# Norms handed over tile by tile, and the last expert block added on chip, in a two-layer hybrid decoder step

## The diff under test

Three norms (layer 0's first, the one before the dense layer, the one before the router) signal each tile as it is scaled, and TensorE waits for one tile at a time: its loops over the eight tiles of features start with the first. Before the dense layer ScalarE now copies the high part of each tile while VectorE scales the next one and subtracts, and the first unit of 48 products goes tile by tile over both halves. In the last expert block VectorE works out the softmax weights and two weighted one-hot matrices early on (`last_weights`), TensorE turns them and the residual `xT` between the last units, and GpSimd gathers the rows of the other eleven blocks, once the eleventh is stored; the rows of the twelfth are set to zero in the scratch. VectorE weighs these gathered rows. The twelfth block's result is copied from PSUM to `y_e`, by ScalarE and VectorE one half each, multiplied by the turned weights (`f_mm`, six float32 products of up to 128x512) and added; it is no longer stored. The buffers of the gathered rows move out of the ring of weights. The tables that number the semaphores' stages, which change along with it, are left out of the diff.

```diff
@@ -422,7 +422,7 @@
         top[0] = kept
         urow = area(P, 3, D)
-        area(P, 2 * D)
+        tail = area(P, 2 * D)
         xhi = area(P, UHIGH, USIZE, base=arena_r)
@@ -458,8 +458,10 @@
         y_e = memT.rearrange("p k n -> p (k n)")[:, 0:D]
         gain_row = memT.rearrange("p k n -> p (k n)")[:, D:2 * D]
-        y_a = ring[:, 0, 0:3 * D].rearrange("p (i d) -> p i d", i=3)
-        y_b = ring[:, 1, 0:3 * D].rearrange("p (i d) -> p i d", i=3)
+        y_a = urow
+        y_b = [tail[:, 0:D], tail[:, D:2 * D], mem_all[:, 1024:1024 + D]]
+        zeros = tail[:, 0:D]
+        w_last, w_part, w_turned = oneh, eq[:, 0, :, :], eq[:, 1, :, :]
         y_o = ring[:, 2, 0:3 * D].rearrange("p (i d) -> p i d", i=3)
@@ -648,13 +650,22 @@
             return m
-        def gate_up(mm, signal, j, low):
+        def gate_up(pe, mm, signal, j, low):
             c0 = (j % 2) * P
-            for u in range(2):
-                m = split_mm(mm, bank[2 * (j % 2) + u][:, 0:NT], KT,
-                             lambda k: (whi[:, j % 2, u * KT + k, :], low[:, u * KT + k, c0:c0 + P]),
-                             lambda k: (uh[:, k, :], uT_r[:, k, :]))
+            if j == 0:
+                for k in range(KT):
+                    pe.wait_ge(S("u_low"), k + 1)
+                    for u in range(2):
+                        out, w_h, w_l = bank[u][:, 0:NT], whi[:, 0, u * KT + k, :], low[:, u * KT + k, c0:c0 + P]
+                        mm(out, w_h, uh[:, k, :], k == 0, False)
+                        mm(out, w_h, uT_r[:, k, :], False, False)
+                        m = mm(out, w_l, uh[:, k, :], False, k == KT - 1)
+            else:
+                for u in range(2):
+                    m = split_mm(mm, bank[2 * (j % 2) + u][:, 0:NT], KT,
+                                 lambda k: (whi[:, j % 2, u * KT + k, :], low[:, u * KT + k, c0:c0 + P]),
+                                 lambda k: (uh[:, k, :], uT_r[:, k, :]))
             m.then_inc(S(signal[0]), signal[1])
@@ -983,7 +994,7 @@
             norm(3, NT)
             mem_project(mm, w, 1, 1)
-            pe.wait_ge(S("nrm_out"), 4)
+            pe.wait_ge(S("nrm_out"), 2)
             w = got("gxb")
@@ -1263,10 +1274,11 @@
             pe.wait_ge(S("ld_wr"), 16)
-            pe.wait_ge(S("nrm_out"), 5)
             for i in range(3):
                 a, z = P * i, min(P * i + P, NT)
                 for k in range(KT):
+                    if i == 0:
+                        pe.wait_ge(*done("u4", k + 1))
                     m = mm(bank[2][0:z - a, NE * i:NE * i + NE], uT[:, k, a:z], wr[:, k, :], k == 0, k == KT - 1)
@@ -1310,6 +1322,19 @@
                     m = tr(bank[6 + g % 2][:, P * t:P * t + P], h_e[:, P * (first + t):P * (first + t) + P], P)
                 m.then_inc(S("m_tr"), 1)
+
+            x_bank = ((2, 3), (6, 7), (1, 0))
+
+            def turn_tokens(e, i):
+
+                rows = P if i < 2 else TS
+                if i == 1:
+                    pe.wait_ge(S("m_tl"), e * GUJ + GUJ)
+                if i == 2:
+                    pe.wait_ge(*done("f_wt"))
+                for k in range(KT):
+                    m = tr(bank[x_bank[i][k // 4]][0:rows, P * (k % 4):P * (k % 4) + P], xT[:, k, P * i:P * i + rows], P)
+                m.then_inc(S("xr_mm"), 1)
@@ -1357,6 +1382,15 @@
                         pe.wait_ge(S("ld_u"), 16 * e + 16)
                         turn_block()
+                    if c == 18 and not more:
+                        pe.wait_ge(*done("m_si", e * GUJ + GUJ))
+                        pe.wait_ge(*done("f_w"))
+                        for i in range(3):
+                            rows = P if i < 2 else TS
+                            m = tr(bank[0][:, P * i:P * i + rows], w_last[0:rows, i, :], rows)
+                        m.then_inc(S("wt_mm"), 1)
+                    if c in (18, 20, 21) and not more:
+                        turn_tokens(e, (18, 20, 21).index(c))
@@ -1368,9 +1402,10 @@
             for i in range(3):
                 rows = P if i < 2 else TS
-                for k in range(KT):
-                    m = tr(bank[(0, 2, 6)[i] + k // 4][0:rows, P * (k % 4):P * (k % 4) + P], xT[:, k, P * i:P * i + rows], P)
-                m.then_inc(S("xr_mm"), 1)
+                pe.wait_ge(*done(f"f_acc{i}"))
+                for half in range(2):
+                    pe.wait_ge(*done(f"f_ye{half}"))
+                    mm(bank[x_bank[i][half]][0:rows, :], w_turned[:, i, 0:rows], y_e[:, 512 * half:512 * half + 512]).then_inc(S("f_mm"), 1)
@@ -1897,7 +1932,7 @@
                 low_part(2, 0)
-            norm(4, xT[:, :, :], NT, uT[:, :, :], FFN1, while_summing, squared=True)
+            norm(4, xT[:, :, :], NT, uT[:, :, :], FFN1, while_summing, squared=True, each="u4")
             low_part(3, 0)
@@ -1953,9 +1988,25 @@
                                 hT_e[:, 0, first:first + n, :].rearrange("p k n -> p (k n)"), ALU.subtract).then_inc(S("m_tl"), 1)
+            def last_weights():
+
+                dve.wait_ge(*done("rt_e"))
+                link(V.tensor_tensor(slot2, one2, bc(E_, 1, 2), ALU.mult))
+                link(V.tensor_reduce(w2s, slot2, AX.X, ALU.add))
+                link(V.tensor_tensor(ws1, w2s[:, 0, :], w2s[:, 1, :], ALU.add))
+                link(V.reciprocal(ws1, ws1))
+                link(V.tensor_tensor(w2s, w2s, bc(ws1, 1, 2), ALU.mult))
+                link(V.tensor_scalar(slots, slots, -float(P * (BLOCKS - 1)), None, ALU.add))
+                for r, out in enumerate((w_last, w_part)):
+                    for i in range(3):
+                        link(V.tensor_scalar(out[:, i, :], C("count"), slots[:, r, i:i + 1], w2s[:, r, i:i + 1], ALU.is_equal, ALU.mult))
+                link(V.tensor_tensor(w_last, w_last, w_part, ALU.add), "f_w")
+
             def block_of(e, more):
                 for c in range(1, UNITS + 1):
+                    if c == 2 and not more:
+                        last_weights()
                     if c in (8, 16):
@@ -1978,12 +2029,7 @@
-            dve.wait_ge(*done("rt_e"))
-            link(V.tensor_tensor(slot2, one2, bc(E_, 1, 2), ALU.mult))
-            link(V.tensor_reduce(w2s, slot2, AX.X, ALU.add))
-            link(V.tensor_tensor(ws1, w2s[:, 0, :], w2s[:, 1, :], ALU.add))
-            link(V.reciprocal(ws1, ws1))
-            link(V.tensor_tensor(w2s, w2s, bc(ws1, 1, 2), ALU.mult))
+            x_bank = ((2, 3), (6, 7), (1, 0))
@@ -1992,9 +2038,17 @@
                 for half in range(2):
                     a = y_a[0:rows, i, 512 * half:512 * half + 512]
-                    link(V.scalar_tensor_tensor(a, a, w2s[0:rows, 0, i:i + 1], bank[(0, 2, 6)[i] + half][0:rows, :], ALU.mult, ALU.add))
-                link(V.scalar_tensor_tensor(y_a[0:rows, i, :], y_b[0:rows, i, :], w2s[0:rows, 1, i:i + 1], y_a[0:rows, i, :],
+                    link(V.scalar_tensor_tensor(a, a, w2s[0:rows, 0, i:i + 1], bank[x_bank[i][half]][0:rows, :], ALU.mult, ALU.add))
+                link(V.scalar_tensor_tensor(y_a[0:rows, i, :], y_b[i][0:rows, :], w2s[0:rows, 1, i:i + 1], y_a[0:rows, i, :],
                                             ALU.mult, ALU.add), f"f_acc{i}")
+
+            def last_y(i):
+
+                rows = P if i < 2 else TS
+                for half in range(2):
+                    a = y_a[0:rows, i, 512 * half:512 * half + 512]
+                    dve.wait_ge(*done("f_mm", 2 * i + half + 1))
+                    link(V.tensor_tensor(a, a, bank[x_bank[i][half]][0:rows, :], ALU.add), f"f_s{i}" if half else None)
@@ -2007,13 +2061,16 @@
                                             ALU.mult, ALU.mult), f"f_y{i}")
-            weigh_y(0)
+            for i in range(3):
+                weigh_y(i)
+            dve.wait_ge(*done("m_pe", BLOCKS * UNITS))
+            dve.wait_ge(S("m_st"), 16 * BLOCKS)
+            link(V.tensor_copy(y_e[:, 512:D], bank[5][:, :]), "f_ye1")
             dve.wait_ge(S("ld_gain"), 16)
-            weigh_y(1)
-            scale_y(0)
-            scale_y(1)
-            weigh_y(2)
-            scale_y(2)
+            for i in range(3):
+                last_y(i)
+            for i in range(3):
+                scale_y(i)
@@ -2149,7 +2206,13 @@
                     if c == 20 and more:
                         high_u(e + 2)
+                    if c == 19 and not more:
+                        act.wait_ge(*done("wt_mm"))
+                        link(f(w_turned.rearrange("p i m -> p (i m)")[:, 0:NT], bank[0][:, 0:NT], ACT.Copy), "f_wt")
                 act.wait_ge(S("m_st"), e * 16 + 16)
+                if not more:
+                    link(f(y_e[:, 0:512], bank[4][:, :], ACT.Copy), "f_ye0")
+                    return
                 for q in range(2):
@@ -2163,7 +2226,7 @@
                 rows = P if i < 2 else TS
-                act.wait_ge(*done(f"f_acc{i}"))
+                act.wait_ge(*done(f"f_s{i}"))
```

(66 more changed lines are left out.)

## The program it belongs to

```python
def rmsnorm(x, g):
    xf = x.astype(jnp.float32)
    return xf * lax.rsqrt(jnp.mean(xf * xf, axis=-1, keepdims=True) + RMS_EPS) * g.astype(jnp.float32)

def swiglu(u, w_gu, w_d):
    g, v = jnp.split(u @ w_gu, 2, axis=-1)
    return (jax.nn.silu(g) * v) @ w_d

def moe_swiglu(u, w_router, w_gu, w_d):
    logits = (u @ w_router).astype(jnp.float32)
    top_v, top_i = lax.top_k(logits, TOP_K)
    gates = jax.nn.softmax(top_v, axis=-1)
    comb = jnp.sum(jax.nn.one_hot(top_i, N_EXPERTS, dtype=jnp.float32) * gates[..., None], axis=-2)
    out = 0.0
    for e in range(N_EXPERTS):
        out = out + comb[..., e:e + 1] * swiglu(u, w_gu[e], w_d[e])
    return out

# per layer: x = x + mixer(rmsnorm(x, norm_mix[i])) ; then
#   layer 0: x = x + swiglu(rmsnorm(x, norm_ffn[0]), w_ffn_gu[0], w_ffn_d[0])
#   layer 1: x = x + moe_swiglu(rmsnorm(x, norm_ffn[1]), w_router[0], w_moe_gu[0], w_moe_d[0])
y_prompt = rmsnorm(xp, norm_final)
y_sample = rmsnorm(xs, norm_final)
```

## Where the time went without the edit

| | before |
|---|---|
| median of 3 runs, us | 1959.46 (1955.51 to 1961.95) |
| the profiled execution's own time, us | 1956.1 |
| its span, us | 1954.2 |
| busy: TensorE, VectorE, ScalarE, us | 1832.1, 1317.2, 922.1 |
| mean granted TensorE clock | 0.954 of full speed |
| 1862 to 1923 us (last expert block): TensorE busy 61.00 of 61, clock 1.00, DMA share | 0.76, at 289 GB/s |
| 1800 to 1860 us: TensorE busy 60.00 of 60, DMA share | 1.00, at 378 GB/s |
| 1923 to 1954 us: TensorE busy, granted clock | 3.21 of 31 us, 0.59 |
| last expert product: start and length, us | 1922.97, 0.62 |
| last low part taken by VectorE: end, us | 1917.30 |
| weighing of one token tile: two passes of half a row, one of a whole row, us | 1.53 and 1.28 |
| waits of TensorE for scaled norm tiles (`uT`, L2691), us | 11.3 in 3 waits, longest 6.3 |
| norm before the dense layer: `rstd` ready, eight tiles scaled in | 318.97, 3.32 us |

### One profiled run, no edit

One profiled execution on the slowest core, in us unless ns is written; L12 is line 12 of the kernel. 1 busy time (PEld: TensorE's weight loads), 2 busy tenths in 40 slices (PEclk: granted clock), 3 DMA queues, 4 the chain that ended last, 5 costly groups with the idle time before them and its releaser, 6 DMA issues.

```text
span 1954.2 us, 27750 instructions
## 1 busy us (share of the span) xinstructions
PE 1832.1 (94%) x10158; PEld 1473.4 (75%) x10158; DVE 1317.2 (67%) x1743; ACT 922.1 (47%) x1241; POOL 71.8 (4%) x104
## 2 busy tenths in 40 slices
PE   7999987999999989999888988999999999999994
PEld 4665656999874477877645777888888888888883
DVE  4543776877432465778552345888888898888985
ACT  2223110000010155776445125877878778787772
POOL 0100010000110000000000001000000000000001
PEclk9999978999999998999899688999999999999997
DMA  5523354776682342333879246999999999999992
GB/s 187 198 87 91 87 124 153 252 273 169 189 302 86 115 143 87 130 109 113 310 266 325 103 146 250 371 376 382 388 372 366 372 386 387 368 372 367 387 377 99
DMA packets 198371, 472.15 MB, mean 242 GB/s; under 512 B 12499, under 2 KB 78287, under 8 KB 196890
## 3 DMA queue, kind: packets, MB, share of 16 engines
q1 hardware_dynamic: 189698, 428.77, 61.2%
q0 software_dynamic: 8576, 42.11, 6.7%
HBM read 455.81 MB, written 29.78 MB: 248 GB/s over the span
## 4 chain that ended last, share of the span: by engine, by line
PE 76%; DVE 5%; issue 2%; ACT 2%; DMA 1%; SPq 1%; POOLq 0%; POOL 0%; DVEq 0%; ACTq 0%
PE bank L2421 69%; PE bank L2424 7%; ACT arena L2970 1%; SPq L2276 1%; DVE arena L1578 1%; DVE uT L2691 0%; DMA arena<-in_cache_nsa 0%; DMA ring<-in_cache_nsa 0%; DMA ring<-scr_y,mem_all 0%; ACT ring L2970 0%; DVE rtmp L2687 0%; DVE ring L2007 0%; DVE uT L1578 0%; DVE ring L1995 0%; DVE arena L1516 0%
## 5 line engine op out<-in xcount | busy, mean ns | idle before, releaser
L2421 PE MATMUL bank<-arena_r 128*128 128x448 f32 (+2 forms) x3176 | 775.6, 357 | 12.7 <-DVE uT_r L672 10.1
L2421 PEld LDWEIGHTS bank<-arena_r 128*128 128x128 f32 x3176 | 584.1, 189 | 73.2 <-DVE uT_r L672 10.5
L1887 DVE TENSOR_TENSOR ring_r<-ring,arena_r 128x1792 fp32r<-128x1792 f32 (+1 forms) x216 | 436.0, 2049 | 48.4 <-ACT arena_r L2970 47.0
L2970 ACT ACTIVATE arena_r<-ring 128x1792 fp32r<-128x1792 f32 (+1 forms) x216 | 369.0, 1726 | 137.7 <-PE bank L2421 118.2
L2970 ACT ACTIVATE arena<-bank 64x256 f32<-64x256 f32 (+11 forms) x419 | 177.8, 434 | 368.6 <-PE bank L2421 202.1
L2421 PE MATMUL bank<-arena 128*128 128x256 f32 (+16 forms) x1486 | 246.9, 358 | 9.3 <-ACT arena L2970 4.0
L2421 PE MATMUL bank<-ring_r,arena_r 128*128 128x448 f32 (+1 forms) x840 | 246.1, 374 | 0.0
L2421 PEld LDWEIGHTS bank<-arena 128*128 128x128 f32 (+9 forms) x1486 | 160.8, 162 | 66.6 <-issue 39.3
L1887 DVE TENSOR_TENSOR arena_r<-arena,arena_r 128x1792 fp32r<-128x1792 f32 (+1 forms) x72 | 138.4, 1935 | 57.2 <-ACT arena_r L2970 55.8
L2421 PEld LDWEIGHTS bank<-ring_r,arena_r 128*128 128x128 f32 x840 | 157.7, 188 | 22.0
L2421 PE MATMUL bank<-arena_r,ring_r 128*128 128x264 f32 x528 | 151.0, 286 | 0.0
(11 more groups left out here) (380 smaller groups left out, 1682.3 us busy)
## 6 DMA issues: line engine op xcount, KB each, us to landing
ring<-in_w_moe_gu SPq DMA_DIRECT2D x144, 896.0 KB, 6.8
ring<-in_w_moe_d SPq DMA_DIRECT2D x60, 1024.0 KB, 7.2
ring<-in_cache_nsa SPq DMA_DIRECT2D x176, 256.0 KB, 4.7
arena<-in_w_moe_gu SPq DMA_DIRECT2D x48, 896.0 KB, 6.7
ring<-in_w_ffn_gu SPq DMA_DIRECT2D x22, 1024.0 KB, 6.6
arena<-in_cache_nsa SPq DMA_DIRECT2D x80, 256.0 KB, 6.0
ring<-in_w_in_a SPq DMA_DIRECT2D x8, 1536.0 KB, 6.7
arena<-in_w_moe_d SPq DMA_DIRECT2D x12, 1024.0 KB, 7.4
```

The lines of the kernel that those rows point to most:

```text
L1887: V.tensor_tensor(unit_low(c), unit_slot(c), unit_high(c), ALU.subtract).then_inc(S("m_sp"), 1)
L2421: return nc.tensor.matmul(out, lhsT, rhs, start=first, stop=last, **kw_)
L2970: return nc.scalar.activation(out, in_, fn, **kw_)
```

## On the chip

The kernel now needs 0.87% less time.

| | before | after |
|---|---|---|
| median, us | 1957.49 (1954.43 to 1961.95, 4 runs) | 1940.97 (1940.08 to 1946.91, 4 runs) |
| ratio of after to before | | 0.9913, 95% interval 0.9894 to 0.9932 |
| the profiled execution: own time and span, us | 1956.1, 1954.2 | 1946.91, 1945.0 |
| last expert product ends, us | 1923.59 | 1929.46 |
| from there to the end of the span, us | 30.6 | 15.5 |

The kernel is faster by 16.5 us by the medians. Its profiled execution is the slowest of the four, 6 us above the median; where those microseconds went is seen further down.

The account below looks back on a forecast made before the run. TensorE, without idle time in the last expert block, was taken as the bound, with a serial tail behind it. 1959.5 - 12.5 + 0.5 - 2 - 2 - 3 = 1940.5 us, range 1933 to 1949.

Parts of the forecast that it names:

- The end: Serial tail after the last expert product: store and gather wait of 16.27 us leaves the path, last scaling near 1939.5, 12.5 off.
- The last block: Last expert block: 27 transposes move its last product from 1923.6 to near 1926.8; VectorE's weights, mostly covered, add 0.5 us.
- the way to a slower kernel: Last block: six gathers and VectorE's weights delay units, TensorE loses clock; some 20 us lost, 1967 us; slower had chance 0.02.
- The norm before the dense layer: Before the dense layer: first unit nearly done by the last low part, second waits for its weights until 330.2; 3 us off.
- The first norm: At layer 0's first norm: most of TensorE's wait among 4.2 us goes; 2 us off.
- the router's: Norm before the router: eight of the products of 0.36 us hide under the norm; 2 us off.

Follow-up runs that it names:

- second profile of the change: The changed kernel run once more without alteration, against the kernel before: 1938.26 us median of 6, ratio 0.9882.
- padded: The changed kernel with sixteen useless products added to the eight that sum the squares ahead of layer 1: 1939.96 us, ratio 0.9916 to the kernel before.

## Review

### Why the prediction was right on the total, and in which steps it was off

Forecast was 1940.5 us, from 12.5 us off the end, 0.5 lost to weights worked out in the last expert block, and 2, 2 and 3 off three norms. Measured were 1940.97 in the first comparison (16.5 less than before, ratio 0.9913) and 1938.26 in a second (20 less, ratio 0.9882). The main cause was the one forecast: the end and the norms, each about half. With the new end alone the kernel took 1949.4 us against 1958.25 (ratio 0.9953, 9.2 us), with the norms alone 1949.15 (0.9932; 9 us by the medians, 13 by the ratio).

**The end: right in mechanism, 2 us too large.** The forecast was that VectorE weighs the gathered rows beside the last products, that copies, six float32 products, additions, roots and scalings follow, and that 12.7 us pass from the last expert product to the last scaling; it was 13.4 (28.4 before). To the end of the span it was 15.5 after and 30.6 before, 15.1 us less. Six products took 5.49 us, 5.0 forecast. That this is the worth of hiding gathers and weighing is shown by holding the gathers back until the last expert product: the kernel then took 1956.11 us, and 34.1 us passed from that product to the end.

**The last block: a term left out of the sum.** Forecast were 3.2 us for the 27 transposes and 0.5 for VectorE's weights, 3.7 in all. Measured were 5.0 (115.0 us against 110.0, from ScalarE's table load for the first gate of the eleventh block to the last expert product; 4.6, 5.6 and 5.9 more than before in three more profiles). The part left out is the gathers: they move 2.1 MB beside weights that already take a DMA share near 1, and the down weights landed 12.1 us after their issue instead of 6.8. The load that cost time was one of gate and up weights before them: ScalarE waited 2.49 us for it, and TensorE 0.57 for the work behind it. With the gathers moved to the seventh block the same stretch took 113.8 us, 3.8 over before, and the seventh grew by 1.8; with the gathers held back until the last expert product it took 113.8 as well. They had been named as the way to a slower kernel only, with up to 20 us, and were not entered in the sum, where they belong with 1 to 2. The two terms that were entered came out: 3.1 us for the transposes and 0.65 for VectorE's weights (a wait of TensorE of 0.40 us for a low part, and the products around it). So the end brought 15.1 - 5.0 = 10.1 us in the trace and not 12.0.

**The norm before the dense layer: right in mechanism, 2 us too small.** The forecast said that the first unit hides under the norm, that the second then waits for its own weights, and that 3 us are won. It did wait for them, 1.04 us, and began at 326.96 instead of 334.38: 7.4 us, of which 2.4 come from the first norm, so 5.0. Of these, 4.4 are waits (10.06 us before; 4.62 and 1.04 after), the rest is the first unit's products, which took less time. The forecast's own two numbers, 330.2 and "near 334", gave 3.8 and were rounded to 3; both were off as well: scaling and subtraction by tiles took 6.6 us in place of the 7.0 of scaling, casting and subtraction whole, so VectorE was done with the second unit's weights earlier, by 329.3 on the time scale of the kernel before, and the second unit had begun there at 334.4. The Trainium skill, Perfetto Trace Analysis, section Optimizing Scalar/DVE Operations, gives this as a rule: where VectorE or ScalarE is not saturated but makes other engines wait, breaking up its instructions may let work end sooner. The trace agrees: TensorE's wait fell from 10.06 to 4.62 us.

**The first norm and the router's: right in mechanism, small in size.** TensorE's wait fell from 4.20 to 1.46 us at the first, where 2 us were forecast and 2.5 to 4.4 appear in the traces, and from 6.33 to 3.50 at the router, where 2 were forecast and about 3 appear at the one-hot matrix.

**What was not forecast: the middle.** With 10 us won at the end and 5.0 + 2.5 + 3 at the norms the sum would be some 21 us; the first comparison gave 16.5. In its profiled execution the kernel reached the first expert block 0.9 us later than the kernel before, with all that the norms had won gone again; its span is 9.2 us shorter, the end's 10.1 less that 0.9. In all five profiles of kernels with the norms by tiles and no useless products added, 4 to 10 us of what was won by the dense layer are gone when the router is reached, in code that the change does not touch. Of it, 4.9 us are in one stretch: 35.23 us before, 40.13 or 40.14 in these five profiles, with the same 199 products, VectorE and ScalarE busy the same 25.8 and 24.7 us, and a granted clock of 0.87 where it was 1.00. Near its start TensorE waits 2.48 us for ScalarE, in all kernels. Another 3 us were lost behind the router in both profiles of the change, where twelve products took 10.6 us at a granted clock of 0.55 instead of 7.5 at 0.79. With useless products added ahead of layer 1 the wait began within 0.02 us of where it began in the second profile of the change, and the clock stayed at 1.00 and the stretch at 35.22. So these microseconds are time at TensorE's lower clock, with the same work in the same order. What makes the clock fall there stays open. The Trainium skill, TensorE: Matmul & The Clock Gate, section What's actually happening, says that the activity monitor behind the clock runs free of the kernel and does not start over with it; by that, the same activity can meet either level. These two traces agree, but do not show that this is the reason. Single executions of the kernels with norms by tiles spread over 18 us in one run and 20 in another (1925.7 to 1944.0, 1935.8 to 1955.7), those of the kernel before over 8 to 12, and the fast ones have the higher mean clock (0.969 at 1925.7, 0.956 at 1944.0). That the total came out within 1 us in the first comparison is in part luck, by misses of opposite sign: end 2 too large, norms 3.5 too small, middle not foreseen.

**Left open.** Why five of five unpadded profiles with norms by tiles met the lower level in that stretch and three of three others (before, the end alone, padded) did not: eight executions can't tell chance from a tie to how much earlier the work comes. The profiles of the change are also its slowest executions, so the loss may be smaller in a typical one.

### What to carry to other kernels

A serial end is shortened by asking of each step what it really needs: the gathers needed eleven of the twelve blocks, and only the twelfth's part had to stand behind the last product, which took the end from 30.6 to 15.5 us. What is moved under a block that already fills TensorE and the DMA is not free; enter it in the sum with its own busy time and its bytes (here 3.1 us of transposes, 0.65 of VectorE's weights and 1 to 2 of gathers against 15.1 won). A bulk step of VectorE between two stages of TensorE is worth cutting into tiles if the next thing that TensorE needs from VectorE is costed too: it, and not the wait that the profile shows, sets the gain (here a wait of 10.06 us, of which 4.4 were won).

### What the runs showed of the hardware

The same wait of TensorE (2.48 us, with the same products before it to within 0.02 us) was followed by a granted clock of 0.50 in one execution and of 1.00 in another, and the stretch of 40 us around it was 4.9 us longer in the first. In this kernel's middle such losses came to 4 to 10 us in five profiles, and single executions of one kernel lay up to 20 us apart, so single profiles of two versions should be compared stage by stage, with the clock of each stage beside it. With six gathers of 2.1 MB beside a weight stream at a DMA share near 1 the down weights took 12.1 us from issue to landing, 6.8 in the kernel before and 6.4 with the gathers held back until the block was done; moved to the seventh block, the gathers left them at 8.6. TensorE, for which the loads go eight units ahead, lost only 1 to 2 us by the gathers.
